# Longer lags between producer and consumer in the mixer of a hybrid decoder block, and one transfer a block for u and z

## What was changed

- x: the constants of the SSM and the preparation of its first block move ahead of most x tiles; ScalarE takes x statistics one tile further ahead; TensorE does 4 x tiles, 4 u groups, 4 x tiles, then alternates.
- SSM: `bu` is issued two slots ahead (was one), `uring` has three buffers (was two), the rotated q has eight buffers (was four), and the fillers of a half slot move behind `ssm_out`.
- u and z: channels are permuted on the host, so that one transfer a block replaces eight.
- GLU and attention: every step that empties PSUM comes one slot later in its engine's order, sums of squares four slots behind (were two), values 17.5 model-us behind their scores (were 12.5).
- Output projection: the residual in two halves, the norm one slot later; `xcomb` and the first `weight_sum` run within the last slots, and the copies of the first feed-forward unit are interleaved with the last tile's norm.

```diff
-K0 = 13
+K0 = 14
-    SC[22 + 2 * _k if _k < K0 else 48 + _k - K0] = _k
+    SC[21 + 2 * _k if _k < K0 else 49 + _k - K0] = _k
...
-    while ztime(_a) < ztime(_z) + 12.5:
+    while ztime(_a) < ztime(_z) + 17.5:
...
-            NORMZ.setdefault(min(_i for _i in (26, 34, 42, 48) if _i >= _z) if _z < 48 else _z, []).append(_k // 4)
+            NORMZ.setdefault(min(_i for _i in (28, 36, 44, 48) if _i > _z) if _z < 47 else _z + 1, []).append(_k // 4)
...
 # TensorE
-            for tt in range(5):
+            for tt in range(4):
                 x_tile(tt)
-            for n in range(11):
+            for n in range(4):
                 u_group(n)
-                x_tile(5 + n)
-            for n in range(11, 16):
-                u_group(n)
+            for tt in range(4, 8):
+                x_tile(tt)
             prep(0, 0)
+            for n in range(4, 12):
+                u_group(n)
+                x_tile(4 + n)
+            for n in range(12, 16):
+                u_group(n)
...
                 rot(S)
-                for i in HALF[2 * S]:
-                    filler(i)
...
                 if S > 0:
                     ssm_out(S - 1, ks)
-                if S < 31:
-                    bu(S + 1)
+                if S not in PREP_PE:
+                    for i in HALF[2 * S]:
+                        filler(i)
+                if S < 30:
+                    bu(S + 2)
...
-                if n >= 2:
-                    sumsq(n - 2)
+                if n >= 4:
+                    sumsq(n - 4)
...
 # product
                 if p == 0:
-                    te.wait_ge(a_os, 64)
-                elif p < 8:
                     te.wait_ge(v_ad, 96)
                     te.wait_ge(a_ex, 64)
+                elif p in (6, 7):
+                    te.wait_ge(a_os, 57 + p)
+                elif p < 6:
+                    pass
...
 # VectorE, x
             constants_a()
-            for tt in range(16):
+            constants_b()
+            for tt in range(4):
                 norm(tt)
                 if tt > 0:
                     x_evac(tt - 1)
-            x_evac(15)
-            constants_b()
             prep_a(0)
+            x_evac(3)
             prep_c(0)
             rope_tables()
+            for tt in range(4, 16):
+                norm(tt)
+                if tt > 4:
+                    x_evac(tt - 1)
+            x_evac(15)
...
 # VectorE, output projection
-            for S in range(68):
-                if S >= 1 and S <= 64:
-                    out_gain(S - 1)
-                if S < 8:
-                    scale(24 + S)
...
+            for S in range(1, 65):
                 z = 48 + S
...
+                if tt >= 0 and cb == 1:
+                    residual(tt, 0)
+                out_gain(S - 1)
+                for k in AVZ.get(z - 1, ()):
+                    if k % 2 == 1:
+                        divide(k)
+                if z - 1 in SC:
+                    row_max(SC[z - 1])
                 if tt >= 0 and cb == 0:
                     row_sum(tt)
-                    residual(tt)
-                if tt >= 0 and cb == 2:
+                if tt >= 0 and cb == 1:
+                    residual(tt, 1)
+                if tt >= 0 and cb == 3:
                     h_norm(tt)
...
 # SyncE, u (z alike)
-                for j in range(8):
-                    dma(out=uring[b8 % 2][16 * j:16 * j + 16, :, :],
-                        in_=uscr[j, b8 * 128:(b8 + 1) * 128, :].rearrange("(g p) c -> p g c", p=16)).then_inc(d_ur[b8 % 2], 16)
+                dma(out=uring[b8 % 3][:, :, :],
+                    in_=uscr[b8].rearrange("j (p g) c -> (j p) g c", g=8)).then_inc(d_ur[b8 % 3], 16)
```

More of the change, by code:

```diff
@@ L80 @@
     _a = _z
-    while ztime(_a) < ztime(_z) + 12.5:
+    while ztime(_a) < ztime(_z) + 17.5:
         _a += 1
-    AVZ.setdefault(_a, []).append(SC[_z])
+    assert _a not in AVZ
+    AVZ[_a] = [SC[_z]]
 for _z in AVZ:
@@ L296, in build_nc @@
         qr = [sb("qr", RK + 6144 + 512 * i, [128, 256], BF16) for i in range(4)]
+        qr8 = [sb("qr8", QO + 16 * KB + 512 * i, [128, 256], BF16) for i in range(8)]
         qr2 = [sb("qr2", RK + 6144 + 1024 * i, [128, 512], BF16) for i in range(2)]
-        uring = [sb("uring", SO + 4096 * i, [128, 8, 256], BF16) for i in range(2)]
+        uring = [sb("uring", o_, [128, 8, 256], BF16) for o_ in (SO, SO + 4096, c1 + 2944 + 4096)]
         tabF = [sb("tabF", SO + 8 * KB + 2048 * i, [128, 2, 256], F32) for i in range(2)]
@@ L576, in scores @@
                     te.wait_ge(d_qp[1], 128)
-                    for s in d_qt:
-                        te.wait_ge(s, 192)
+                    for s in range(8):
+                        te.wait_ge(d_qt[s], 128 if s < 4 else 64)
                     te.wait_ge(v_ms, 3)
@@ L691, in tensor_program @@
             u_group(18)
+            bu(1)
             ks = 2
@@ L714, in tensor_program @@
                     zconv(ZCONV[tt])
-            for n in range(34):
+            for n in range(36):
                 z = 16 + n
-                for k in AVZ.get(z, ()) if n < 32 else ():
-                    values(k)
                 if n < 32:
+                    for k in AVZ.get(z, ()):
+                        values(k)
                     glu(n)
-                if n < 32 and z in SC:
-                    scores(SC[z])
-                if n >= 2:
-                    sumsq(n - 2)
+                    if z in SC:
+                        scores(SC[z])
+                if n >= 4:
+                    sumsq(n - 4)
             for S in range(64):
@@ L984, in rope_sum @@
                         ve.wait_ge(d_qt[n % 4], 16 * (n // 4))
-                else:
-                    qb = qr2[(n // 2) % 2][:, 256 * (n % 2):256 * (n % 2) + 256]
-                    if n < 52:
-                        ve.wait_ge(d_qt[n % 4], 192)
+                elif n < 48:
+                    qb = qr8[m % 8][:, :]
+                    if m == 0:
+                        ve.wait_ge(g_prep, 30)
+                        ve.wait_ge(v_prep, 66)
+                    if m >= 8:
+                        ve.wait_ge(d_qt[m % 8], (64 if m % 8 < 4 else 0) + 16 * (m // 8))
+                else:
+                    qb = qr2[P % 2][:, 256 * (n % 2):256 * (n % 2) + 256]
+                    if P < 2:
+                        ve.wait_ge(d_qt[0 + 2 * P], 64)
+                        ve.wait_ge(d_qt[1 + 2 * P], 64)
                     else:
-                        ve.wait_ge(d_qp[(n // 2) % 2], 16 * ((n - 48) // 4))
+                        ve.wait_ge(d_qp[P % 2], 16 * (P // 2))
                 if n < 16:
@@ L1055, in out_gain @@
                     ve.wait_ge(d_gp, 32)
-                if cb == 0 and tt >= 1:
-                    ve.wait_ge(v_xr, 3 * tt - 1)
+                if cb in (0, 2) and tt >= 1:
+                    ve.wait_ge(v_xr, 4 * tt - 2 + cb // 2)
                 tt_(out=Ab[:, cs], in0=ps[:, cb % 2, :], in1=gpm[:, cs], op=ALU.mult).then_inc(v_ab, 1)
@@ L1062, in row_sum, with residual @@
                 ve.tensor_reduce(out=sc(24 + tt % 2), in_=sc(16 + 4 * (tt % 2), 4), axis=AX.X, op=ALU.add).then_inc(v_xr, 1)
-            def residual(tt):
+            def residual(tt, h):
+                hs = slice(1024 * h, 1024 * h + 1024)
                 ve.wait_ge(a_hr, 5 * tt + 2)
@@ L1082, in xcomb @@
                                                       (n3, b11, b22, ALU.add))):
+                    if n not in steps:
+                        continue
                     if blk == 0 and n == 0:
@@ L1086, in xcomb @@
                     if blk == 0 and n == 2:
+                        ve.wait_ge(d_an, 256)
+                    if blk == 0 and n == 4:
                         ve.wait_ge(p_op, 64)
@@ L1193, in rows1, with sums, cosines @@
                     op1=ALU.add).then_inc(v_ep, 1)
+            def sums(half):
+                for i in HALF[half] if half >= 0 else ():
+                    if i >= 48:
+                        rope_sum(i - 48)
+            def cosines(half):
+                for i in HALF[half]:
+                    if i >= 48:
+                        rope_a(i - 48)
             consts()
             constants_a()
-            for tt in range(16):
+            constants_b()
+            for tt in range(4):
                 norm(tt)
@@ L1200, in vector_program @@
                     x_evac(tt - 1)
-            x_evac(15)
-            constants_b()
             prep_a(0)
+            x_evac(3)
             prep_c(0)
             rope_tables()
+            for tt in range(4, 16):
[3 more added lines that the diff above has]
+            x_evac(15)
             turn(0)
             for S in range(32):
+                if S < 31:
+                    turn(S + 1)
                 scan(S, 0)
+                sums(2 * S - 2)
                 if S > 0:
[L1210 to L1215, removed]
+                    cosines(2 * S - 1)
                 scan(S, 1)
@@ L1218, in vector_program @@
                 if S > 0:
```

(178 more changed lines are left out.)

99 lines of the change are left out of this document (50 added, 49 removed).

## The computation

```python
xn = rms_norm(x, g_pre_mix)                       # x: (8, 2048, 2048) float32
q, k, v, u = split(xn @ w_in, [1024, 1280, 1536]) # u: 1024 SSM channels
attn = sliding_window_attention(rotary(q), rotary(k), v, sinks)   # 16 heads of 64, window 128
y = s5_ssm(u, ...)                                # 64 groups of 16 channels, 64 complex states each
z = gelu(y)
ssm = z * sigmoid(z @ w_glu + b_glu)
mix = concat[rms_norm(attn), rms_norm(ssm)] @ w_o
h = x + rms_norm(mix, g_post_mix)
out = h + rms_norm(swiglu(rms_norm(h), w_gate, w_up, w_down), g_post_ffn)   # width 5632
```

## Baseline

| what | value |
|---|---|
| time, median of 3 runs | 2869.6 us (2744.0 to 3107.9) |
| profiled execution, its own time | 2737.35 us |
| its span on the slowest core | 2735.7 us (8 cores: 2720.3 to 2735.7) |
| granted TensorE clock, mean of a core | 0.965 to 0.968 |
| busy: PE / PEld / DVE / ACT / POOL | 90% / 44% / 57% / 29% / 20% |
| DMA | 479,824 packets, 342.29 MB, 182,016 packets under 512 B |

### One profiled run, no edit

One profiled execution on the slowest core, in us unless ns is written; L12 is line 12 of the kernel. 1 busy time (PEld: TensorE's weight loads), 2 busy tenths in 40 slices (PEclk: granted clock), 3 DMA queues, 4 the chain that ended last, 5 costly groups with the idle time before them and its releaser, 6 DMA issues.

```text
span 2735.7 us, 40744 instructions; the slowest of 8 cores (2720.3 to 2735.7 us)
## 1 busy us (share of the span) xinstructions
PE 2464.0 (90%) x12686; PEld 1203.5 (44%) x12896; DVE 1557.3 (57%) x2436; ACT 806.0 (29%) x1628; POOL 555.7 (20%) x650
## 2 busy tenths in 40 slices
PE   3887889867778878999999999999999999999998
PEld 2434567723333333444444444444444444444443
DVE  4665786456676657777777702004778877720003
ACT  4533433455554542222222200002222222210002
POOL 0134665533332310111011011100101011011112
PEclk9988999999999998999999999999999999999999
DMA  9566947534566576866766696666999976775557
GB/s 254 131 102 109 113 77 104 129 112 119 145 169 170 155 188 101 139 87 83 93 87 84 93 176 108 106 104 111 162 169 172 182 92 84 93 116 77 77 77 254
DMA packets 479824, 342.29 MB, mean 125 GB/s; under 512 B 182016, under 2 KB 442496, under 8 KB 470656
## 3 DMA queue, kind: packets, MB, share of 16 engines
q0 software_dynamic: 260944, 173.10, 46.2%
q1 hardware_dynamic: 218672, 166.57, 23.0%
HBM read 406.65 MB, written 63.96 MB: 172 GB/s over the span
## 4 chain that ended last, share of the span: by engine, by line
PE 74%; DVE 8%; issue 6%; DMA 5%; ACT 4%; SPq 1%; POOL 1%; DVEq 0%; ACTq 0%; POOLq 0%
PE ps L650 37%; PE ps L676 22%; PE ps L617 3%; PE ps L441 2%; PE ps L452 2%; PE ps L554 2%; PE ps L463 2%; DMA ws.6_48<-w_in 1%; ACT hn.144_186 L1525 1%; PE ps L588 1%; DVE ast.26_68 L1018 1%; DMA raw.150_192<-w_up 1%; DVE ast.27_69 L1018 1%; DVE xr.140_182 L1069 1%; DVE xr.139_181 L1069 1%
## 5 line engine op out<-in xcount | busy, mean ns | idle before, releaser
L1177 DVE TENSOR_TENSOR hf.236_278<-ps,gpo.191_233 128x512 f32<-128x512 f32 x16 | 11.1, 691 | 252.0 <-ACT junk.146_188 L1574 238.3
L650 PE MATMUL ps<-hnT.145_187,wsm.155_197 128*128 128x512 bf16 x517 | 120.2, 379 | 0.6
L650 PE MATMUL ps<-hnT.145_187,wsm.154_196 128*128 128x512 bf16 x517 | 120.2, 379 | 0.6
L650 PE MATMUL ps<-hnT.145_187,wsm.153_195 128*128 128x512 bf16 x517 | 120.2, 379 | 0.6
L650 PE MATMUL ps<-hnT.145_187,wsm.152_194 128*128 128x512 bf16 x518 | 120.1, 379 | 0.5
L1115 DVE TENSOR_TENSOR wsm.155_197<-raw.151_193 128x1024 bf16<-128x1024 bf16 x110 | 74.7, 682 | 53.2 <-PE ps L676 47.6
L1574 ACT ACTIVATE ps<-ps 128x512 f32<-128x512 f32 x32 | 18.6, 582 | 291.9 <-DVE ev.177_219 L1170 140.6
L1574 ACT ACTIVATE junk.146_188<-ps 128x512 bf16<-128x512 f32 x16 | 9.6, 597 | 257.1 <-PE ps L676 257.1
L1809 POOL DMA_DIRECT2D raw.148_190<-w_gate x22 | 25.3, 1149 | 278.8 <-PE ps L650 210.7
L1115 DVE TENSOR_TENSOR wsm.152_194<-raw.148_190 128x1024 bf16<-128x1024 bf16 x110 | 74.7, 682 | 10.3 <-DMA raw.148_190<-w_gate 10.1
L1115 DVE TENSOR_TENSOR wsm.154_196<-raw.150_192 128x1024 bf16<-128x1024 bf16 x110 | 75.0, 682 | 7.6 <-DMA raw.150_192<-w_up 7.6
(11 more groups left out here) (1449 smaller groups left out, 6240.6 us busy)
## 6 DMA issues: line engine op xcount, KB each, us to landing
raw.148_190<-w_gate POOLq DMA_DIRECT2D x22, 1024.0 KB, 9.2
raw.149_191<-w_up POOLq DMA_DIRECT2D x22, 1024.0 KB, 9.2
raw.151_193<-w_gate POOLq DMA_DIRECT2D x22, 1024.0 KB, 11.8
raw.150_192<-w_up POOLq DMA_DIRECT2D x22, 1024.0 KB, 11.2
woscr<-w_o POOLq DMA_DIRECT2D x16, 512.0 KB, 9.9
xr.139_181<-x SPq DMA_DIRECT2D x8, 1024.0 KB, 5.9
xr.140_182<-x SPq DMA_DIRECT2D x8, 1024.0 KB, 6.5
hscr<-xr.139_181 SPq DMA_DIRECT2D x8, 1024.0 KB, 4.0
```

The source lines that it names most:

```text
L650: mi = mm(ps[:, (2 + p) % 8, :], lhsT=lhs[:, c, :], rhs=rhs[:, c, :], start=(c == 0), stop=(c == 7))
```

## Timing with the edit

The kernel now needs 0.56% more time.

| | before | changed |
|---|---|---|
| median, 5 runs each | 2869.6 us (2741.7 to 3107.9) | 2758.45 us (2756.1 to 3097.1) |
| ratio to the kernel before | 1 | 1.0056, 95% interval 1.0043 to 1.0069 |
| spans of the 8 cores | 2720.3 to 2735.7 us | 2731.1 to 2754.2 us |
| granted clock | 0.965 to 0.968 | 0.959 to 0.965 |

The medians mislead, since in some runs of most kernels here one die had a lower clock and the run took longer: the ratio, and every time and ratio from here on, is of the other runs alone. The change makes the kernel slower by 0.56%, some 15 us (2742.8 to 2758.0 us, means), where 77 us less had been forecast. That is clear of the noise, but well within 2%.

A forecast was written before the change was run, and what follows sets the result against it. TensorE was taken to bound the kernel, with gains only in the first 1050 us; 35 + 12 + 10 + 10 + 10 = 77 us off the profiled 2737 us gave 2660 us, range 2615 to 2735.

The forecast's parts named there:

- Output projection: TensorE's waits for the square (38.7 us) and the attention division (30.4 us): half of 69.1 us goes, 35 us less.
- Start: Waits for normalised x, 44.5 us, mostly first loads; constants moved ahead cost about what earlier preparation gives: 0.
- GLU: Sum of squares waits 18.8 us for the previous sum's reciprocal root; two more slots of lag take off 12 us.
- Entry to the feed-forward: Input combinations start inside the last projection tile, so their 15.9 us wait mostly goes: 10 us less.
- SSM: 300 to 450 us has 22.4 us without a matmul; inputs two slots ahead save 10 us over the stage.
- Clock: Granted clock, 0.90 to 0.93 of full in the first 1050 us: fewer gaps keep it up, 10 us less.
- The other side: Block 0's preparation between x tiles and longer attention lags start 50 us of new waits, gaps stay: 2745 us, no faster.

## Afterwards

### Why the prediction was wrong

The main cause of the measured outcome is the place of the attention division in VectorE's order. In the changed output projection it comes behind the gain of the slot's block, which VectorE cannot start before TensorE has ended that block, while TensorE's very next matmuls, the values of the next pair, wait for the division. The kernel took 2758 us with it there (1.0056 of the kernel before) and 2677 us with it moved ahead of the gain, all else as changed (0.973); and the kernel before, given only the late division, went from 2751 to 2814 us. Point by point, with the forecast of 77 us less:

- **Output projection, 35 us less forecast.** The step said that two waits of 69.1 us in all sat behind whole-tile vector work, that the change cuts that work in halves and gives more slack, and so half of them would go. Measured: the stage took 31.2 us more, 364.6 to 395.8. This is the step that failed. For the square it held: its wait fell from 38.7 to 9.9 us. What was not done was to walk the new order of VectorE's instructions against TensorE's. "One slot later" was read as more slack, and for a consumer it is; the division, however, is a producer for TensorE, and one slot later put it behind an instruction that ends with TensorE's own present block. A cycle of the two engines comes out of that, paid at each of 26 pairs: 0.7 us of gain and about 1.3 us of division with nothing on TensorE (a wait of 2.25 us), and more where half a residual stands ahead too (3.8 us). The wait rose from 30.4 to 77.8 us. With the division ahead of the gain the two waits came to 25.9 us, 43 less than before, and the stage took 309.1 us, 55 less than before: the forecast's 35 was there to be had, and more.
- **Start, nothing forecast.** The step said that the constants ahead of the x tiles cost what the earlier preparation gives. Measured 15.1 us more up to the last u group, and 18 us of the whole time come back with the old order. This step failed too, as a term put at nothing. The constants are not free: with them ahead the first tile reaches TensorE at 37.5 us and not at 18.9, and the first u group starts 4.7 us later. The other 10.4 us come behind it, where TensorE has four x tiles in a row whose first statistic waits in ScalarE's order for the evictions of the four u groups before it: TensorE is idle there for 13.6 us. These two shares are read from the trace; only the whole start was put back in a run.
- **GLU, 12 us forecast.** 16.0 us less in the stage itself (114.6 to 98.6), 18.3 with the gap behind it. The mechanism is as forecast: the 18.8 us of waiting for the reciprocal root fell to 3.6. That the total fits is partly luck, since two things that nobody had put in the sum nearly cancel: the waits for the squares went from 19.7 us to nothing, and 13.7 us of new waits for the attention's probabilities came.
- **Entry to the feed-forward, 10 us forecast.** 10.7 us less from the last projection matmul to the end. The wait of 15.9 us before the first product is gone, the product now follows the last projection matmul without a gap, and 7.6 us came back some 27 us later as a wait for the first copies.
- **SSM, 10 us forecast.** 10.3 us less from the last u group to the GLU. TensorE's waits there fell from 33.8 to 23.0 us: the 16.3 us for VectorE's products of `bu` and the 3.8 us for the u transfer went, as two slots of lead were meant to do, and other waits, most of them for ScalarE's kernel copies (4.5 to 12.5 us), took half of it back. No run took this part alone.
- **Clock, 10 us forecast.** The sign was wrong, as it hung on the first point: in the output projection the granted clock fell from 0.92 to 0.89, over the whole core from 0.965 to 0.963, and with the division ahead of the gain it rose to 0.98 in that stage.
- **The other side.** The forecast named new waits of longer attention lags and of the preparation between the x tiles as its way to no gain, 2745 us with 50 us of them and gaps that do not close. The time is near that, but this is mostly luck: the gaps for the square, the GLU and the entry did close, and what cost was the place of one instruction, not the length of a lag. No gain over 2% had been given 34%. A walk through one slot of both engines' orders, which needs no run, would have shown the late division behind the gain.

With both costs taken out, the changed kernel takes 2652 us against 2751, some 99 us less. So three of the five terms (GLU, entry, SSM) were right to within a few us, and the sum failed on two orders of instructions.

### What to carry to other kernels

In a pipeline in which each engine has one fixed order, moving work later is slack only for work whose result nobody waits for in the same slot: for each moved instruction write down who waits for it and which instruction now stands just ahead of it, and ask what that one waits for. If the one ahead waits for the end of the consumer's own block, the two engines take turns, and the profile shows it as a short wait repeated at nearly every step, with the producer idle just before. Count the times of a wait, not only its sum, before taking a share of it off.

### What the runs showed of the hardware

In the output projection a wait was worth about one and a half times its length. When the division was moved ahead of the gain, its wait fell by 57.4 us and the stage by 86.7, because the same matmuls (1625 and 1626 recorded) were busy for 30 us less. When it was moved late in the kernel before, TensorE's waits in the stage grew by 38 us in all (the division's by 68, the square's 30 less) and the stage by 62.4. The single rows show two levels: just after a 3.8 us wait two matmuls of 512 columns stand 0.42 us apart, and some 5 us later pairs of them start every 0.43 us, 0.215 us each, that is 1.2 and 2.4 GHz. Timeline of TensorE, core 0, changed kernel:

```profile
790.81 0.40 PE L606 MATMUL ps<-v1.5_47,PT.136_178 128*128 128x65 bf16 x8 [2.25 <-DVE attn.138_180 L1073]
791.26 0.38 PE L624 MATMUL ps<-Wo.140_182,qT.3_45 128*128 128x512 bf16 x1
791.48 0.60 PE L624 MATMUL ps<-Wo.141_183,qT.3_45 128*128 128x512 bf16 x2
...
799.06 0.59 PE L624 MATMUL ps<-Wo.147_189,M1.2_44 128*128 128x512 bf16 x2
803.44 0.60 PE L606 MATMUL ps<-v1.5_47,PT.136_178 128*128 128x65 bf16 x8 [3.78 <-DVE attn.138_180 L1073]
804.26 0.63 PE L624 MATMUL ps<-Wo.140_182,qT.3_45 128*128 128x512 bf16 x1 [0.22 <-issue]
804.68 1.06 PE L624 MATMUL ps<-Wo.141_183,qT.3_45 128*128 128x512 bf16 x2
...
809.60 0.59 PE L624 MATMUL ps<-Wo.140_182,qT.3_45 128*128 128x512 bf16 x2
...
810.03 0.59 PE L624 MATMUL ps<-Wo.141_183,qT.3_45 128*128 128x512 bf16 x2
```

Before the long wait the matmuls ran 0.215 us apart. Not every wait is followed by the lower level at once: behind the one of 2.25 us that ends at 790.8, the matmuls go on 0.22 us apart.

Over the stage, the granted clock and the waits go together in four kernels: 0.98 with 20 us of waiting for the division (division ahead of the gain), 0.92 with 30 and 39 more for the square (kernel before), 0.89 with 78 (changed kernel), 0.86 with 98 (kernel before with the late division). The Trainium skill, TensorE: Matmul & The Clock Gate, section "A second HAM failure mode: psum-queue depth-cycling", tells of a kernel that cycles through PSUM banks, in which frequent short idles between groups of matmuls make the array's clock swing between its two levels, and says that the throughput is lost in those swings. The trace agrees: the projection uses two PSUM banks in turn, and both levels stand in the rows above, within 25 us.
